# Residuals on one engine, read from the bank; a later norm and deferred first steps in a fused two-block transformer kernel

## The edit

- The residual of both seams runs on VectorE alone, in groups of 1, 1 and seven times 2 tiles, where VectorE and GpSimd shared it in groups of 1, 3 and 4. It reads the spread norm from SB[1] and not from ScalarE's copy; the low parts follow one group behind. All five folds of the squares are on VectorE too (GpSimd did two).
- The fourth weight unit (number AHEAD) of up1_0 and in2 is split before the residual instead of after it.
- Norm 4 is applied from round two of up1_0; the X, F, G and M steps of round one are done in round two, with four buffers (upb) for results. Norm 6 and the first head's steps come 3 points later in in2.
- TensorE does products on constants (idle_work), 4, 2 and 5 of them, around the waits of norms 3 and 5.

```diff
+NORM6 = 11
+LATE = 4
-    if it == 0 and s == 1:
+    if it == 0:
         at = POINTS * s + q
-        out = [(n, it) for n, p in IN2_STEPS if p == at - 1 and n[1] == "0" and p < 2 * POINTS - 1]
-        out = [("norm6", 0)] * (q == 0) + out + [("spread6", 0)] * (q == 2)
+        out = [(n, 0) for n, p in IN2_STEPS if (p + LATE if n[1] == "0" else p) == at]
+        out = [("norm6", 0)] * (at == NORM6) + out + [("spread6", 0)] * (at == NORM6 + 2)
...
+        upb = sb("upb", [P, 4, T])
...
+        FILL_IN = {3: (4, 2, 5), 5: (4, 2, 5)}
...
-        RESIDUAL = {0: (1, "dve"), 1: (4, "dve"), 4: (8, "pool"), 8: (12, "dve"), 12: (16, "pool")}
+        RESIDUAL = ((0, 1), (1, 2), (2, 4), (4, 6), (6, 8), (8, 10), (10, 12), (12, 14), (14, 16))
...
-        def residual(eng, chain, t):
-
-            b = RESIDUAL[t][0]
-            tiles = slice(t, b)
-            r = rsb[:, 0:1, :].to_broadcast([P, b - t, T])
+        def residual(eng, chain, a, b):
+
+            tiles = slice(a, b)
+            r = SB[1][:, 0:T].unsqueeze(1).to_broadcast([P, b - a, T])
             chain(eng.tensor_tensor(y[:, tiles, :], y[:, tiles, :], r, ALU.mult))
             chain(eng.tensor_tensor(x[:, tiles, :], x[:, tiles, :], y[:, tiles, :], ALU.add))
...
+        UP_FIRST = (("X0@0", "X1@0", "X2@0", "X3@0", "F0@0", "F1@0"),
+                    ("F2@0", "G0@0", "M1@0", "X0@1"),
+                    ("F3@0", "G2@0", "M3@0", "X1@1", "F0@1"),
+                    ("X2@1", "F1@1", "G0@1"))
...
+            if st.name == "up1_0":
+
+                for it in range(2):
+                    for p in range(st.nm):
+                        for name in UP_FIRST[p] if it else ():
+                            step(name[:2], int(name[3]))
+                        mtile(st, it, p, False)
+                lo = 2
...
+            def idle_work(n):
+
+                for _ in range(n):
+                    mm(SB[3][:, 0:T], ident, cs[:, 0:T], True, True)
...
+                    if c == 0 and n in (3, 5):
+
+                        end.then_inc(unit_used, 1)
                 if split_sum:
+                    if n in FILL_IN:
+                        idle_work(FILL_IN[n][0])
 
                     pe.wait_ge(sqy, KT * ((n - 1) // 2))
...
                 end.then_inc(nsum, 1)
+                if n in FILL_IN:
+                    idle_work(FILL_IN[n][1])
...
                 end.then_inc(nbc, 1)
+                if n in FILL_IN:
+                    idle_work(FILL_IN[n][2])
...
@@ ScalarE
             for st in stages:
-                for n in NORM_BEFORE.get(st.name, ()):
-                    norm(n)
+                if st.name in ("up1_0", "in2"):
+                    split(st, 0, AHEAD)
...
@@ VectorE, fill_x
-                    dve.wait_ge(ncopy, n)
+                    dve.wait_ge(nbc, n)
                     dve.wait_ge(yg, KT * (n // 2 - 1))
-                    c = Chain(dve, res_dve, 6, n // 2 - 2)
+                    c = Chain(dve, res_dve, RES_STEPS, n // 2 - 2)
+                    done = 0
+                    for a, b in RESIDUAL:
+                        residual(dve, c, a, b)
+                        if a:
+                            for t in range(done, a):
+                                low_part(hS[:, t, :], t, f)
+                            done = a
+                    for t in range(done, KT):
+                        low_part(hS[:, t, :], t, f)
+                    c.end()
+                    return
...
@@ VectorE
                 for n in NORM_BEFORE.get(st.name, ()):
                     norm(n)
+                    split(st, 0, AHEAD)
...
                     if st.name == "in2":
 
-                        look_ahead(st, 0, 0)
-                    fold(dve, n, 2, 5)
+                        look_ahead(st, 0, 1)
+                        look_ahead(st, 0, 2)
+                    fold(dve, n, 0, 5)
...
@@ GpSimd
-                    if n in (4, 6):
-
-                        pool.wait_ge(ncopy, n)
-                        pool.wait_ge(yg, KT * (n // 2 - 1))
-                        c = Chain(pool, res_pool, 4, n // 2 - 2)
-                        for t in (4, 12):
-                            residual(pool, c, t)
-                    if n != 7:
-                        fold(pool, n, 0, 2)
                     power(n)
```

More of the change, by code:

```diff
@@ L361, in build @@
         sig_done, mix_c, mixed_done = sem("sigmoid_done"), sem("gated"), sem("mixed_done")
-        x_added, res_dve, res_pool, x_done = (sem(f"x_{n}") for n in ("added", "residual", "residual_pool", "done"))
+        x_added, res_dve, x_done = (sem(f"x_{n}") for n in ("added", "residual", "done"))
         stored = sem("stored")
@@ L413, in accumulator @@
             return SB[p] if is_wide(st, it) and p in (2, 3) else G[st.bank(p)]
-        RESIDUAL = {0: (1, "dve"), 1: (4, "dve"), 4: (8, "pool"), 8: (12, "dve"), 12: (16, "pool")}
+        RESIDUAL = ((0, 1), (1, 2), (2, 4), (4, 6), (6, 8), (8, 10), (10, 12), (12, 14), (14, 16))
+        RES_STEPS = 2 * len(RESIDUAL)
         def residual_done(n, t):
[L420 to L423, removed]
+            group = [t in range(a, b) for a, b in RESIDUAL].index(True)
+            return res_dve, RES_STEPS * (n // 2 - 2) + 2 * group + 2
         def wait_x(eng, n, t):
@@ L428, in wait_x @@
                 eng.wait_ge(x_in[t // 4], 16)
-            elif n and t in RESIDUAL:
+            elif n and t in [a for a, _ in RESIDUAL]:
                 eng.wait_ge(*residual_done(n, t))
-        def residual(eng, chain, t):
-            b = RESIDUAL[t][0]
-            tiles = slice(t, b)
-            r = rsb[:, 0:1, :].to_broadcast([P, b - t, T])
+        def residual(eng, chain, a, b):
+            tiles = slice(a, b)
+            r = SB[1][:, 0:T].unsqueeze(1).to_broadcast([P, b - a, T])
             chain(eng.tensor_tensor(y[:, tiles, :], y[:, tiles, :], r, ALU.mult))
             chain(eng.tensor_tensor(x[:, tiles, :], x[:, tiles, :], y[:, tiles, :], ALU.add))
+        COPIED = {n: i + 1 for i, n in enumerate((0, 1, 2, 4, 6, 7))}
         FOLD_BASE = {0: 0, 4: 5, 6: 10}
@@ L524, in run_stage @@
             lo = 0
-            if wraps or n == 1 or st.name == "mix2":
+            if st.name == "up1_0":
[5 more added lines that the diff above has]
+                lo = 2
+            elif wraps or n == 1 or st.name == "mix2":
                 body(0, True, n == 1)
@@ L678, in wide_start @@
                             mm(bank[:, T:], l_w, act[:, 0:T], False, False)
-                            if kk == 0 and p == 0 and st.prev:
+                            if kk == 0 and p == 0 and st.prev and st.name not in NORM_BEFORE:
                                 one.then_inc(unit_used, 1)
@@ L692, in mtile @@
                         wide_start(st)
-                        norm_sums(NORM_IN[st.name])
                     return
@@ L716, in mtile @@
                         norm_sums(NORM_IN["pre"])
-                    if spreads and kk == (4 if st.wide else 13):
+                    if st.name == "up1_0" and isinstance(it, int) and it == 1 and p == 0 and kk in (1, 9):
+                        (norm_sums if kk == 1 else norm_spread)(NORM_IN[st.name])
+                    if spreads and st.name == "up2_0" and kk == 0:
+                        norm_sums(NORM_IN[st.name])
+                    if spreads and st.name != "up1_0" and kk == (4 if st.wide else 13):
                         norm_spread(NORM_IN[st.name])
@@ L787, in in2_stage @@
                                 end = mm(acc_bank, x_l, h_w, False, kk == KT - 1)
-                                if half == 0 and kk % KPG == 0:
+                                if half == 0 and kk % KPG == 0 and (h or kk):
                                     one.then_inc(unit_used, 1)
@@ L810, in norm_sums @@
                 end.then_inc(nsum, 1)
+                if n in FILL_IN:
+                    idle_work(FILL_IN[n][1])
             def norm_spread(n):
                 pe.wait_ge(npow, n + 1)
-                if n:
-                    pe.wait_ge(ncopy, n)
+                if n in (4, 6):
+                    pe.wait_ge(res_dve, RES_STEPS * (n // 2 - 1))
+                elif n:
+                    pe.wait_ge(ncopy, COPIED[{3: 2, 5: 4, 7: 6}.get(n, n - 1)])
                 for c in range(2):
@@ L911, in step @@
                     if h == 0:
-                        pe.wait_ge(ncopy, 7)
+                        pe.wait_ge(ncopy, COPIED[6])
                     else:
@@ L1017, in in2_stage @@
                                     step(name, of)
-                            if q % 2 == 0:
+                            if q % 2 == 0 and (it, s, q) != (0, 0, 0):
                                 look_ahead(st, it, KG * s + q // 2)
@@ L1032, in mtile @@
                 when = splits_when(st, it, p, last)
-                if when == "before":
+                if when == "before" and not (st.name == "up1_0" and isinstance(it, int) and it == 0 and p == 0):
                     splits(st, it, p, last)
```

(36 more changed lines are left out.)

## The program it belongs to

```python
def first_block(x, ...):
    h = rmsnorm(x, pre_mix_g); proj = h @ w_in
    o_a = swa_sink_attention(...); o_b = forgetting_attention(...)
    mix = concatenate([rmsnorm(o_a), rmsnorm(o_b)]) @ w_out
    x = x + rmsnorm(mix, post_mix_g)                  # norm 3, then residual
    h = rmsnorm(x, pre_ffn_g)                         # norm 4
    gate, val = split(causal_dwconv(h @ w_up, conv_w, conv_b))
    y = (gelu(gate) * val) @ w_down
    return x + rmsnorm(y, post_ffn_g)                 # norm 5, then residual

def second_block(x, ...):
    proj = rms_norm(x, g_mix) @ w_in                  # norm 6
    ya = dilated_attention(...) @ w_branch_a; yb = moba_attention(...) @ w_branch_b
    x = x + (sigmoid(g_a) * ya + sigmoid(g_b) * yb) @ w_out
    h2 = rms_norm(x, g_mlp)                           # norm 7
    return x + square(relu(h2 @ w_up)) @ w_down
```

## Where the time went without the edit

| what | value |
|---|---|
| time, median of 3 runs | 2643.83 us (2641.62 to 2645.67) |
| the profiled execution: its time, its span | 2642.45 us, 2640.7 us |
| mean granted clock of TensorE | 0.991 |
| TensorE (PE) busy | 2560.3 us, 97% of the span |
| VectorE (DVE) busy | 1789.1 us, 68% |
| ScalarE (ACT) busy | 1291.2 us, 49% |
| GpSimd (POOL) busy | 280.0 us, 11% |
| DMA, mean | 175 GB/s |

### Profiler output for the unedited kernel

How to read it: one execution, slowest core, us unless ns; L and a number is a source line. 1 busy time by engine, 2 the same in 40 slices (tenths; PEclk the granted TensorE clock), 3 DMA queues, 4 the chain that set the end, 5 groups by cost and what they waited for, 6 DMA issues and landing times.

```text
span 2640.7 us, 44360 instructions
## 1 busy us (share of the span) xinstructions
PE 2560.3 (97%) x14612; PEld 2248.0 (85%) x14612; DVE 1789.1 (68%) x2904; ACT 1291.2 (49%) x2374; POOL 280.0 (11%) x303
## 2 busy tenths in 40 slices
PE   7999979999999999979999999999999999999999
PEld 6888768888888888869999988887888888888888
DVE  7777779875886788675555556667766565665664
ACT  6656545434444444546555565455544444444443
POOL 1000133310330233130000000000100000000000
PEclk9999989999999999989999999999999999999999
DMA  6444435556555555525555545556555555555554
GB/s 226 147 148 137 155 128 172 187 174 197 182 179 183 191 189 184 188 93 192 171 162 173 166 133 187 188 178 203 185 177 190 185 183 189 186 186 186 184 188 137
DMA packets 163249, 461.42 MB, mean 175 GB/s; under 512 B 17962, under 2 KB 37310, under 8 KB 163134
## 3 DMA queue, kind: packets, MB, share of 16 engines
q1 hardware_dynamic: 163134, 459.91, 53.1%
HBM read 457.71 MB, written 2.13 MB: 174 GB/s over the span
## 4 chain that ended last, share of the span: by engine, by line
PE 85%; DVE 7%; ACT 4%; issue 2%; DMA 1%; POOL 1%; SPq 0%; POOLq 0%; DVEq 0%; ACTq 0%
PE G L655 75%; PE SB L655 8%; DVE wlo L1264 2%; DVE wlo L1271 1%; PE MB L655 1%; PE SB L844 1%; DVE sq L1582 1%; DVE x L438 1%; ACT y L1068 1%; POOL rs L1781 1%; DVE hS L1643 1%; DMA raw<-in_in 0%; ACT whi L996 0%; ACT vT L1161 0%; ACT hS L1201 0%
## 5 line engine op out<-in xcount | busy, mean ns | idle before, releaser
L655 PE MATMUL G<-hS,whi 128*128 128x512 f32 x3712 | 1312.9, 400 | 29.5 <-DVE wlo L1271 12.4
L655 PE MATMUL G<-hS,wlo 128*128 128x256 f32 x3712 | 1007.8, 282 | 0.0
L1271 DVE TENSOR_TENSOR wlo<-raw,whi 128x1024 fp32r<-128x1024 f32 (+3 forms) x790 | 904.0, 1185 | 93.9 <-ACT whi L996 78.3
L655 PEld LDWEIGHTS G<-hS,whi 128*128 128x128 f32 x3712 | 689.2, 189 | 186.1 <-DVE wlo L1271 14.3
L996 ACT ACTIVATE whi<-raw 128x1024 fp32r<-128x1024 f32 (+3 forms) x790 | 753.1, 999 | 70.5 <-DMA raw<-in_mix 27.1
L655 PEld LDWEIGHTS G<-hS,wlo 128*128 128x128 f32 x3712 | 704.0, 190 | 20.5
L655 PE MATMUL G<-aS,whi 128*128 128x512 f32 x1952 | 682.9, 399 | 2.4 <-DVE og L1341 2.2
L1049 ACT ACTIVATE tmp<-G 128x256 f32<-128x256 f32 x374 | 143.9, 385 | 952.4 <-PE G L655 951.8
L655 PE MATMUL G<-aS,wlo 128*128 128x256 f32 x1952 | 526.6, 281 | 6.9 <-DVE aS L462 4.6
L655 PEld LDWEIGHTS G<-aS,whi 128*128 128x128 f32 x1952 | 358.6, 188 | 81.6 <-DVE og L1341 3.4
L655 PEld LDWEIGHTS G<-aS,wlo 128*128 128x128 f32 x1952 | 368.7, 189 | 21.5 <-DVE aS L462 5.5
(11 more groups left out here) (168 smaller groups left out, 1885.9 us busy)
## 6 DMA issues: line engine op xcount, KB each, us to landing
raw<-in_up SPq DMA_DIRECT2D x304, 512.0 KB, 4.7
raw<-in_dn SPq DMA_DIRECT2D x160, 512.0 KB, 4.6
raw<-in_in SPq DMA_DIRECT2D x192, 256.0 KB, 3.2
raw<-in_in SPq DMA_DIRECT2D x64, 512.0 KB, 4.6
raw<-in_out SPq DMA_DIRECT2D x64, 512.0 KB, 4.9
raw<-in_dn SPq DMA_DIRECT2D x64, 448.0 KB, 3.8
raw<-in_mix SPq DMA_DIRECT2D x64, 384.0 KB, 3.1
raw<-in_mix SPq DMA_DIRECT2D x64, 320.0 KB, 3.3
```

What stands on the lines that cost most here:

```text
L655: return pe.matmul(o, w, m, start=start, stop=stop, skip_group_check=False)
L1271: dve.tensor_tensor(wlo[:, slot, a * P:b * P], raw[:, h0 % RAW_SLOTS, 0:(b - a) * P], whi[:, slot, a * P:b * P].bitcast(F32), ALU.subtract ...
```

## Timing with the edit

New time over old: 0.995, so faster.

The changed kernel takes 2630.01 us (median of 5 runs, 2627.86 to 2631.91) against 2643.83 us before: ratio 0.995, with a 95% interval of 0.9935 to 0.9964. It is 13.8 us faster, where 20.8 us were forecast; the time lies in the range of 2614 to 2634 us. Its profiled execution has a span of 2630.3 us and a mean granted clock of 0.995.

What follows compares the result with a forecast made beforehand. TensorE was taken to bound the kernel except at two seams. Gains of 9 to 10, 0.4 and 13 to 15 us, less about 4 us given back, made about 20 us less: 2623 us, range 2614 to 2634 us.

Steps and rivals of the forecast that it cites:

- VectorE alone needs some 19 us for a residual: Both seams: two single tiles about 2 us, seven pairs about 10 us, sixteen low parts 6.7 us, some 19 us.
- The last low part near 397 us and near 1171 us: First seam's last low part near 397 instead of 405.5 us; second's near 1171 instead of 1179.1 us.
- The first seam shorter by 9 to 10 us, the second by 13 to 15 us: Gain at each seam from low parts delivered earlier by VectorE alone; at the second, one weight unit is already split.
- late squares: Second seam: the constant products may hold up the squares by 1 to 2 us.
- The clock held up by the constant products: First seam: with its clock held up, TensorE ends 1 us after the last low part instead of 3 or 4.
- The bank read in place of a copy saves 0.4 us: At the residual: reading the bank instead of a ScalarE copy saves 0.4 us.
- About 4 us given back: Loss in all: TensorE's waits for wlo, 1 to 3 us after each seam, and second seam's squares 1 to 2 us late.
- The folds on VectorE add 2.5 us: At the seams: folds, now all on VectorE, add 2.5 us before the next weight splits.
- The deferred convolutions fit in VectorE's slack: First up round: its deferred convolutions fit in VectorE's slack; no size given.
- The way to end slower: VectorE's single queue starves weight transfers behind both seams for over 12 us each, giving 2649 us; chance of slower 0.04.

## Looking back

### Why the prediction was right, and where it was wrong

The main cause of the gain is that VectorE no longer works beside GpSimd at the two seams, the stretches ahead of up1_0 (from some 372 us) and in2 (from some 1148 us), each counted from TensorE's sums of squares. With the residuals and folds put on VectorE alone, in the new groups and order, and nothing else of the change, the kernel took 2632.19 us, 12.1 us less than before; the whole change gains 13.8 us. With four GpSimd multiplies that nobody needed put beside each residual, the changed kernel took 2639.20 us and so lost 9.2 us of it. How much of the rest comes from the new grouping, the order of the low parts or the folds was not separated.

- VectorE alone needs some 19 us for a residual: right. It took 18.4 us at both seams. An add of 256 elements took 0.42 us where it took 2.44 us beside GpSimd.
- The Trainium skill (SBUF — State Buffer, Who interferes with whom) says that a VectorE instruction with two inputs in SBUF contends with a GpSimd instruction that reads SBUF, and that one with at most one such input, outside VectorE's 2-port modes, doesn't. The runs agree: beside GpSimd's multiplies, adds of two SBUF tiles went from 0.42 to 1.54 and 1.67 us, while multiplies with one input in the bank stayed at 0.41 and 0.42 us.
- The last low part near 397 us and near 1171 us, counted from the seams' starts 24.6 and 22.9 us: right. It came 24.5 and 23.4 us after them.
- The first seam shorter by 9 to 10 us, the second by 13 to 15 us, before anything is given back: right at the first (the first finished product was read 9.2 us earlier) and nearly so at the second (the second head began 12.4 us earlier, with 0.8 us for late squares already given back in that).
- The clock held up by the constant products as part of the gain, 2 to 3 us at the first seam: wrong. Without them the clock was 0.50 from 375 to 385 us, the first finished product was read 0.6 us later, and the kernel took 2628.18 us, with an interval that overlaps that of the change. TensorE made up most of its delay once the clock was back, as VectorE's pace sets when tiles come.
- The bank read in place of a copy saves 0.4 us: not seen at the first seam. There the early weight split sat on VectorE until 381 us, and the first multiply came 1.1 us after the spread ended. At the second seam it came at once, where it came 0.4 us after the spread before.
- About 4 us given back, as waits for wlo (1 to 3 us a seam) and late squares at the second seam (1 to 2 us): this is the term that failed, in size and in kind. The late squares came as said: 2.28 us into the seam with the constant products and 0.73 us without, of which 0.8 us reached TensorE's products. But in the two stretches TensorE waited for no wlo. It waited 3.65 us for the spread of norm 4, 1.42 us for that of norm 6 and 2.24 us for the first head's turning, and the clock fell to 0.50 behind the first of these waits and to 0.71 around the last. The gain shrank from 9.2 to 5.6 us at the first seam and from 12.4 to 7.0 us at the second, 9 us in all.
- The folds on VectorE add 2.5 us: right in size (4.92 us for five, 2.40 us for three before). At the second seam they and nine weight splits behind them held up the mean of norm 6, and not the splits themselves.
- The deferred convolutions fit in VectorE's slack: right in the changed kernel, where TensorE waited for none of them up to 430 us. But little room was left for them there: with only the two means moved forward the kernel took 2626.71 us, and TensorE waited 5.53 us for a read-out behind two convolutions and two splits; the convolutions waited for a copy on ScalarE behind weight splits. With spread and copy moved forward as well the kernel took 2621.81 us, and that wait was gone.
- The way to end slower, weights starved for over 12 us behind each seam, did not come: TensorE's three waits behind the two seams add up to 7.3 us, and none is for wlo.

So the forecast of 2623 us took the gain of the residual nearly rightly, and missed what the later norms cost: the mean and the copy of norm 4 stand behind weight splits that wait for data, in the queues of VectorE and ScalarE, and the mean of norm 6 stands behind folds and splits on VectorE. What remains open is how the early split and the bank read share what is left: neither was tried alone. The residual alone and the whole change end within 2.2 us of each other, so the other parts together gave next to nothing as they were ordered. They brought the second head's start from 31.4 to 26.6 us into its seam, and the waits for norm 6 took most of that back.

### What to carry to other kernels

Where two engines share a long elementwise step, look in the trace for instructions of one that last as long as those of the other; if they do, giving all of it to one engine can be faster than sharing. When a small step of a chain (a mean, a copy) is moved later, look at what stands ahead of it in the queue of each engine that the chain visits: here a mean of 0.2 us, behind work that waited for data, cost TensorE 3.65 us. Before keeping TensorE's clock up with extra products, see whether another engine sets the pace: here it did, and the extra products brought nothing that can be seen and put off the second seam's squares by 1.5 us.

### What was not expected of the hardware

Beside GpSimd, VectorE's multiply with one input in a PSUM bank took 0.41 us for 256 and 0.68 us for 512 elements, the same as without GpSimd, while adds of two SBUF tiles of the same sizes went from 0.42 to between 1.54 and 1.76 us and from 0.69 to 1.67 us.

Without the constant products TensorE was busy for 1.58 us from 375 to 380 us, and its granted clock was 0.50 there and up to 385 us (17 products in the last 5 us, against 30 in the next 5). The first finished product came 0.6 us later than with them, and the kernel no later. With them, at full clock, TensorE was busy for only 3.24 and 4.36 us of the stretches 380 to 385 and 385 to 390 us, as VectorE delivered the tiles more slowly than TensorE used them up.
